# A hybrid decoder layer on eight cores: hand-placed order replaced by a list scheduler, with DMA transposes, tanh gates and a running-sum pooling

## What was changed

The whole program is emitted anew. What it does:

- Every operation is recorded with an assumed cost and a priority number. A list scheduler simulates the engines and two DMA streams (300 bytes per ns) and fixes each engine's order; each product gets a PSUM tile that the scheduler puts in any of the 8 banks. Some operations may go to VectorE, ScalarE or GpSimd as the scheduler finds them free.
- Priorities put the output projection and the pooling input of neighbouring groups beside each other. The sample states go in pairs into groups 1 and 2 (before: one by one at the end of group 2).
- sigmoid(x) becomes (1 + tanh(x/2))/2, with the halves folded into weights and constants; tanh and silu are marked as one table, Ln and Exp as the other.
- Transposes of the groups 1 to 3's inputs, of k, of the recurrence output and of the channel stage's inputs are DMA transposes issued by SyncE. Group 0's inputs stay on TensorE.
- g_mix and g_mlp are multiplied into the loaded weights (8 pieces for each of 9 blocks of w_in and 8 blocks of w_up).
- Pooling over w tokens is one scan (add the new, subtract the old).
- w_up blocks load as their slots become free in group 3, then w_down. The 16-row tiles of the output and down products are packed four to the array; the last tile of `down` is done in halves.

```diff
+SEM = 90.0
+PE_DRAIN = 170.0
+TAB = 1350.0
+RESERVE = 2
 class Prog:
-    def add(self, eng, emit, reads=(), writes=(), dma=False, is_output=False):
+    def add(self, eng, emit, reads=(), writes=(), cost=300.0, dma=0, is_output=False, tab=None, prio=None, after=(), lat=0.0):
...
+    def schedule(self):
...
+                    k = (s - pen if s - pen > fe + 1.0 else fe, op.prio + (TABPEN if pen else 0.0), op.idx)
+                    if cand is None or k < cand[0]:
+                        cand = (k, s, op)
...
+            for t in op.tiles:
+                if t.bank is None:
+                    b = place(t)[1]
+                    t.bank = b
...
+                work = op.dma / 300.0
...
+        def load_block(n, p):
+            i = SLOT[n]
+            casts.append(wcast(wblk[i], w_in[:, C0[n]:C0[n] + 512].rearrange("(k p) n -> p k n", p=128), r_w[i].bufs, 1 << 21, after=after_cast(2)))
...
+                add({"dve": (270, ts), "act": (660, ac), "pool": (650, ts)}, None, reads=[b_pk], writes=[r_w[i].bufs[k]])
...
+        def dma_T(dst, src, rd, wr, nbytes, **kw):
+            add("sp", lambda h: h.dma_start_transpose(out=dst, in_=src), reads=rd, writes=wr, dma=nbytes * 2, cost=600, **kw)
...
-                    act(v2(T1[m][:, dcol:544]), o, AF.Sigmoid, b, r_T1[m].bufs, scale=-1.0)
+            add("act", lambda h: h.activation(out=v2(T1[m][:, dcol:544]), in_=o(), func=AF.Tanh, scale=-0.5), reads=[t], writes=r_T1[m].bufs, cost=c_act(544 - dcol), tab="a")
...
-            while k < w:
...
-                tt(dst[:, lo - 16:528], src[:, lo - off:544 - off], src[:, lo - k - off:544 - k - off], ALU.add, bsrc, bd)
+                add("dve", lambda h: h.tensor_tensor_scan(out=s[:, 0:512], data0=u[:, 32:544], data1=u[:, 32 - w:544 - w], initial=win[:, m:m + 1], op0=ALU.add, op1=ALU.subtract),
+                    reads=bu + [b_win[m]], writes=bs, cost=1300)
...
+                        for k in range(8):
+                            j = k % 4
+                            x = h.matmul(ps[32 * j:32 * j + 16, p.bank, :], lhsT=mT[:, k, c:c + 16], rhs=wo[:, k, hs], start=(k < 4), stop=(k >= 4))
...
+        def load_wup(j):
+            activate(r_wup[j])
+            wcast(wup[j], w_up[:, j * 512:(j + 1) * 512].rearrange("(k p) n -> p k n", p=128), r_wup[j].bufs, 1 << 21)
+            for k in range(8):
+                add("pool", lambda h, k=k: h.tensor_scalar(out=wup[j][:, k, :], in0=wup[j][:, k, :], scalar1=gmlp[:, k:k + 1], scalar2=None, op0=ALU.mult),
...
+            if g > 0:
+                for t in range(4):
+                    at(G - 20 + 2 * t)
+                    out_proj(g - 1, t, None)
...
+            if g in (1, 2):
+                for b in range(4):
+                    pair(4 * (g - 1) + b, G + 52 + 3 * b)
...
+        P.schedule()
         P.emit_all(nc, es)
```

More of the change, by code:

```diff
@@ L23, in __init__ @@
         self.r = []
+class PT(Buf):
+    __slots__ = ("n", "bank", "ops")
+    def __init__(self, name, n=1):
+        super().__init__(name)
+        self.n = n
+        self.bank = None
+        self.ops = []
 class Op:
-    __slots__ = ("eng", "emit", "deps", "sig", "dma", "dsem", "dval", "sigcnt", "prev_same_sem")
+    __slots__ = ("eng", "emit", "deps", "sig", "dma", "dsem", "dval", "sigcnt", "prev_same_sem", "cost", "prio", "tab", "tiles", "kids", "left",
+                 "ready", "fin", "idx", "out", "lat", "wr", "alts")
     def __init__(self, eng, emit, dma):
@@ L79, in add @@
             b.r = []
[L80 to L90, removed]
-        return op
-    def emit_all(self, nc, es):
+        for b in list(reads) + list(writes):
+            if isinstance(b, PT) and op not in b.ops:
+                b.ops.append(op)
+                op.tiles.append(b)
@@ new lines, in add, with offer, bank_free, place @@
+        self.ops.append(op)
+        return op
+    def schedule(self):
+        for op in self.ops:
+            op.left = len(op.deps)
+            op.ready = 0.0
+            for d in op.deps:
+                d.kids.append(op)
+        avail = {e: [] for e in ENGS}
+        free = {e: 0.0 for e in ENGS}
+        table = [None]
+        dfree = [0.0, 0.0]
+        bank_tile = [None] * NBANK
+        left_ops = {}
+        bank_fin = [0.0] * NBANK
+        def offer(op):
+            for e in (op.alts or (op.eng,)):
+                avail[e].append(op)
+        for op in self.ops:
+            for t in op.tiles:
+                left_ops[id(t)] = len(t.ops)
+            if op.left == 0:
+                offer(op)
+        def bank_free(b):
+            t = bank_tile[b]
+            if t is not None and left_ops[id(t)] > 0:
+                return None
+            return bank_fin[b]
+        def place(t):
+            best = None
+            for b in range(NBANK - t.n + 1):
+                fs = [bank_free(b + i) for i in range(t.n)]
+                if any(f is None for f in fs):
+                    continue
+                k = (max(fs), b)
+                if best is None or k < best:
+                    best = k
+            return best
+        want = sorted((op for op in self.ops if op.eng == "pe" and op.tiles), key=lambda o: (o.prio, o.idx))
+        head = [0]
+        done = set()
+        def lowest():
+            while head[0] < len(want) and id(want[head[0]]) in done:
+                head[0] += 1
+            return want[head[0]] if head[0] < len(want) else None
+        def nfree():
+            return sum(bank_free(b) is not None for b in range(NBANK))
+        nleft = len(self.ops)
+        log = []
+        while nleft:
+            pick = None
+            low = lowest()
+            spare = nfree()
+            for e in ENGS:
+                fe = free[e]
+                cand = None
+                for op in avail[e]:
+                    s = max(fe, op.ready)
+                    pen = 0.0
+                    if e == "act" and op.tab is not None and table[0] is not None and op.tab != table[0]:
+                        s += TAB
+                        pen = TAB
+                    ok = True
+                    for t in op.tiles:
+                        if t.bank is None:
+                            p = place(t)
+                            if p is None or (op is not low and spare - t.n < RESERVE):
+                                ok = False
+                                break
+                            s = max(s, p[0])
+                    if not ok:
+                        continue
+                    if op.alts:
+                        mine = s + op.alts[e][0]
+                        if any(max(free[o], op.ready) + op.alts[o][0] < mine - 1.0 for o in op.alts if o != e):
+                            continue
+                    k = (s - pen if s - pen > fe + 1.0 else fe, op.prio + (TABPEN if pen else 0.0), op.idx)
+                    if cand is None or k < cand[0]:
+                        cand = (k, s, op)
+                if cand is not None and (pick is None or cand[1] < pick[1]):
+                    pick = (e, cand[1], cand[2])
+            if pick is None:
+                for e in ENGS:
+                    for op in avail[e][:10]:
+                        print(e, op.prio, [t.name for t in op.tiles], op.emit.__code__.co_firstlineno)
+                print([(t.name, left_ops[id(t)], [(o.eng, o.left, o.prio) for o in t.ops]) for t in bank_tile if t is not None and left_ops[id(t)] > 0])
+            assert pick is not None, "no operation can be placed"
+            s, op = pick[1], pick[2]
+            e = pick[0]
+            for o in (op.alts or (op.eng,)):
+                avail[o].remove(op)
+            op.eng = e
+            if op.alts:
+                op.cost, op.emit = op.alts[e]
+            done.add(id(op))
+            for t in op.tiles:
+                if t.bank is None:
+                    b = place(t)[1]
+                    t.bank = b
+                    for i in range(t.n):
+                        old = bank_tile[b + i]
+                        if old is not None:
+                            for o in old.ops:
+                                if o not in op.deps:
+                                    op.deps.append(o)
+                        elif self.psum_init is not None and self.psum_init not in op.deps:
+                            op.deps.append(self.psum_init)
+                        bank_tile[b + i] = t
+            if op.dma:
+                free[e] = s + op.cost
+                mine, other = (0, 1) if e == "pool" else (1, 0)
+                st = max(dfree[mine], s + op.cost + 1200.0)
+                work = op.dma / 300.0
+                both = min(max(0.0, dfree[other] - st), 2.0 * work)
+                end = st + work + both / 2.0
+                if both > 0.0:
+                    dfree[other] += both / 2.0
+                dfree[mine] = end
+                op.fin = end + 700.0
+            else:
+                free[e] = s + op.cost
+                op.fin = s + op.cost + (PE_DRAIN if e == "pe" else 0.0) + op.lat
```

(150 more changed lines are left out.)

1333 lines of the change are left out of this document (621 added, 712 removed).

## The program it belongs to

```python
h = rmsnorm(x, g_mix);  z = h @ w_in                       # 1024 -> 4608
u, q, f, v, og, ga, gb = split(z)
# branch A: trailing mean over 2/4/8/16 tokens (4 channel groups) minus the token
ya = (pool_mix(u) @ w_pool_per_group * pool_scale) @ w_a
# branch B: gated linear recurrence, 4 heads of 128 x 128
fg = lb + (1 - lb) * sigmoid(f); k = 1 - fg
S_t = diag(fg_t) S_{t-1} + k_t outer v_t;  o_t = S_t^T silu(q_t)
yb = (rmsnorm(o, g_onorm) * silu(og)) @ w_b
x = x + (sigmoid(ga) * ya + sigmoid(gb) * yb) @ w_out
# channel stage
x = x + square(relu(rmsnorm(x, g_mlp) @ w_up)) @ w_down
y = rmsnorm(x, g_final)
# the 16 sample tokens do one step each from given states (16 x 4 x 128 x 128)
```

## The kernel as it stood

| what | before |
| --- | --- |
| time, median of 3 runs | 1141.54 us (1140.91 to 1142.56) |
| profiled execution: span of the slowest core (core 5) | 1146.5 us |
| spans of the eight cores in that execution | 1126.5 to 1146.5 us |
| busy: TensorE, VectorE, ScalarE, GpSimd | 971.7, 441.1, 375.8, 167.3 us |
| TensorE busy in 0 to 150 us | 94.2 of 150 us |
| in 150 to 450 us | 261.7 of 300 us |
| in 450 to 700 us | 184.9 of 250 us |
| in 700 to 1147 us | 430.8 of 447 us |
| DMA moved | 90.64 MB in 57432 packets |
| first instruction of `down` | 729.4 us |

### Profiler output for the unedited kernel

One profiled execution on the slowest core, in us unless ns is written; L12 is line 12 of the kernel. 1 busy time (PEld: TensorE's weight loads), 2 busy tenths in 40 slices (PEclk: granted clock), 3 DMA queues, 4 the chain that ended last, 5 costly groups with the idle time before them and its releaser, 6 DMA issues.

```text
span 1146.5 us, 15310 instructions; the slowest of 8 cores (1126.5 to 1146.5 us)
## 1 busy us (share of the span) xinstructions
PE 971.7 (85%) x5200; PEld 487.1 (42%) x5200; DVE 441.1 (38%) x657; ACT 375.8 (33%) x645; POOL 167.3 (15%) x192
## 2 busy tenths in 40 slices
PE   3693898979889787656689789999999999999997
PEld 1451564434434343222255334444444444478543
DVE  2533453646436553362554244213422342133211
ACT  3255341256314651223433123223322332233222
POOL 1100243003400234234244210000000000000000
PEclk9885687899989899777689899999999999999999
DMA  9970264401032002432368999032003200210021
GB/s 194 143 139 1 56 122 86 149 30 38 19 127 75 20 1 83 148 110 75 96 115 118 183 197 176 3 110 74 1 1 110 74 1 9 85 55 1 1 81 52
DMA packets 57432, 90.64 MB, mean 79 GB/s; under 512 B 2829, under 2 KB 37261, under 8 KB 57340
## 3 DMA queue, kind: packets, MB, share of 16 engines
q0 software_dynamic: 23968, 30.41, 18.2%
q1 hardware_dynamic: 33388, 59.25, 15.6%
HBM read 95.49 MB, written 25.03 MB: 105 GB/s over the span
## 4 chain that ended last, share of the span: by engine, by line
PE 65%; DMA 8%; DVE 8%; ACT 6%; issue 6%; POOL 4%; SPq 1%; DVEq 0%; ACTq 0%; POOLq 0%
PE ps L552 36%; PE ps L1193 21%; PE ps L563 5%; ACT arena L530 5%; DVE arena L533 5%; POOL arena L533 4%; DMA arena<-xp 3%; DMA nhs<-arena 3%; ACT L530 2%; DMA arena<-xs 1%; DVE arena L637 1%; PE ps L575 1%; DVE arena L616 1%; DMA arena<-meta 1%; DVE arena L795 0%
## 5 line engine op out<-in xcount | busy, mean ns | idle before, releaser
L552 PE MATMUL ps<-arena 128*128 128x512 bf16 (+2 forms) x2720 | 527.7, 356 | 28.4 <-ACT arena L530 14.2
L552 PEld LDWEIGHTS ps<-arena 128*128 128x128 bf16 x2720 | 271.3, 102 | 255.6 <-issue 74.2
L530 ACT ACTIVATE arena<-arena 128x1024 bf16<-128x1024 f32 (+7 forms) x249 | 152.7, 627 | 433.0 <-DVE arena L533 127.7
L530 ACT ACTIVATE arena<-ps 128x512 f32<-128x512 f32 (+5 forms) x312 | 181.0, 596 | 316.2 <-PE ps L552 256.9
L1193 PE MATMUL ps<-arena 128*128 128x512 bf16 (+1 forms) x1088 | 235.6, 379 | 7.6 <-DVE arena L533 7.6
L533 DVE TENSOR_TENSOR arena<-ps,arena 128x512 f32<-128x512 f32 (+6 forms) x180 | 137.4, 781 | 214.9 <-DMA arena<-xp 48.3
L533 DVE TENSOR_TENSOR arena<-arena 128x512 bf16<-128x512 f32 (+7 forms) x221 | 161.7, 736 | 136.4 <-ACT arena L530 130.5
L533 POOL TENSOR_TENSOR arena<-arena 128x512 f32<-128x512 f32 (+6 forms) x130 | 137.8, 1074 | 399.3 <-DVE arena L533 242.0
L563 PE MATMUL ps<-arena 128*128 128x512 bf16 (+2 forms) x544 | 153.3, 445 | 33.6 <-POOL arena L533 14.3
L1193 PEld LDWEIGHTS ps<-arena 128*128 128x128 bf16 (+1 forms) x1088 | 105.6, 97 | 137.4 <-issue 9.7
L563 PEld LDWEIGHTS ps<-arena 128*128 128x128 bf16 (+2 forms) x544 | 57.0, 109 | 116.8 <-issue 82.5
(11 more groups left out here) (78 smaller groups left out, 198.4 us busy)
## 6 DMA issues: line engine op xcount, KB each, us to landing
arena<-xp SPq DMA_DIRECT2D x32, 512.0 KB, 6.0
arena<-w_in POOLq DMA_DIRECT2D x9, 1024.0 KB, 16.3
x1d<-arena SPq DMA_DIRECT2D x16, 512.0 KB, 3.7
arena<-w_up POOLq DMA_DIRECT2D x8, 1024.0 KB, 11.0
arena<-x1d SPq DMA_DIRECT2D x16, 512.0 KB, 3.9
y_p<-arena SPq DMA_DIRECT2D x16, 512.0 KB, 2.9
arena<-w_down POOLq DMA_DIRECT2D x4, 1280.0 KB, 36.5
arena<-sth SPq DMA_DIRECT2D x16, 256.0 KB, 3.0
```

What stands on the lines that cost most here:

```text
L530: P.add("act", lambda h: h.activation(out=out, in_=in_, func=func, **kw), reads=reads, writes=writes)
L552: i = h.matmul(ps[:, bb, 0:m], lhsT=wfn(k), rhs=rfn(k, c, m), start=(k == 0), stop=(k == K - 1))
```

## Timing with the edit

Faster: a run takes 13.2% less time than it did.

| what | before | after |
| --- | --- | --- |
| time, median | 1141.22 us (4 runs, 1137.71 to 1142.56) | 991.31 us (4 runs, 989.06 to 1083.02) |
| ratio after to before | | 0.868 (0.866 to 0.870) |
| profiled execution, span of the slowest core | 1146.5 us | 987.5 us (its own time 989.06) |
| busy: TensorE, VectorE, ScalarE, GpSimd | 971.7, 441.1, 375.8, 167.3 us | 873.2, 433.4, 347.3, 291.9 us |

Executions in which one half of the chip's cores ran at a lower granted clock, as in the run after of 1083 us, are left out of every ratio and comparison here; the other three runs after lie between 989.1 and 992.5 us.

A forecast was written before the change was run, and what follows sets the result against it. TensorE bounds from 700 us on; before that it is starved by VectorE, ScalarE and GpSimd chains and loads, and its clock falls. The terms sum to 122 us off 1141.5 us, giving 1020 us, range 960 to 1090.

The forecast's parts named there:

- the first group: First 100 us, 42.6 us lost to idleness at clock 0.84: paced by weight loads, which stay, so 10 us back.
- the way into the channel stage: Switch to the channel stage, where w_down still takes long to land: 10 us back.
- the stretch with the sample tokens: 450 to 550 us: two thirds of 35 idle plus a quarter of 65 busy us come back, 35 us.
- Steady groups: 150 to 450 us: half of the about 25 of each 100 us lost to idleness and clock comes back, 35 us.
- the transposes' term: Transposes leave TensorE: main group is 23.0 us, five of its 34 tiles stay, so 20 us back.
- The tail and the 16-row tile: Down product's last 16-row tile, 13.9 of 235.6 us, packed four to the array, and a shorter tail: 12 us back.
- The way to the slower side: DMA transposes landing tens of us late stall TensorE's fixed order, clock falls toward 0.74: 1175 us; chance of slower 0.08.

## Looking back

### Why the prediction was right, and where its terms were off

The forecast was 1020 us (960 to 1090), clearly faster; 991 us was measured. Its reason was right: in the mixer half TensorE stood idle or at a low granted clock, and interleaving gives that back. **The main cause of the measured 150 us is that the scheduler draws TensorE work forward into the gaps of the recurrence, the gates and the loads.** With that alone taken away (TensorE strictly in priority order, all else new) the kernel took 1137 us. In the traces the idle time of TensorE fell from 175 to 115 us (about 107 with the matmuls that have no record) and the cost of its low clock from 81 to 28 us. That 1137 us is also nearly the time of the kernel before (1141 us) is partly chance: strict priorities lost 66 us in groups 1 and 2 against the order placed by hand, and gained 77 us in the other stretches, where the parts of the change were not tried one by one.

The sum came within 29 us with some luck: the first group and the way into the channel stage were put 33 and 29 us too low, the stretch with the sample tokens 30 us too high.

- *Steady groups: 35 us from the order, and about 20 for transposes in the whole kernel.* 54 us were measured in groups 1 and 2 (125 and 129 us became 100 each, clock 0.89 and 0.93 became 1.00). With 50 of the 62 transposes back on TensorE these groups took 102 and 106 us, so some 46 of the 54 us are not owed to those transposes: the order's term was a little low. With all 62 back the whole kernel took some 13 us more (6 to 20), so the transposes' term was, if anything, high, although it had left out those of k and of the recurrence's output. Only about 20 us of the whole gain come from overlapping neighbouring groups: with a barrier between groups on TensorE the kernel took 1013 us.
- *The first group: 10 us.* This term was mis-sized most: 43 us, 23 of them the clock (0.78 became 0.94) and 20 idleness. The forecast took the stretch as paced by weight loads. But up to the end of group 0's mixer the DMA share was 0.59 before and 0.89 after, so the loads had room. The forecast had read the DMA share of the first 100 us (0.79) for the whole stage; the second 50 us of it were at 0.59, the next 50 at 0.31. Drawing work forward gives only part of this: the end of group 0's mixer came at 198 us before, at 155 us after, and at 172 us with TensorE in strict priority order. Which of the other parts gave those first 26 us was not tried. The clock's part also differs between cores: on cores 0 and 1 of the kernel before, the clock in this stretch was 0.88.
- *Sample stretch in group 3: 35 us.* 5 us were measured. The sample states did fit into groups 1 and 2, which took 100 us each with them, and the gain was taken back by the change itself: 64 scalings of w_up on GpSimd, 1.6 us each, were placed before 0.2 us copies. A copy of a gate held up its multiplication on VectorE, that held a PSUM bank, and TensorE waited 29 us for two such banks, behind 16 scalings each. Left out, the scalings gave back about 40 us (949 to 958 us). The forecast named them as added work and gave them no price in the sum. The Trainium skill, "GPSIMD Engine Reference", section "4.1 Engine selection", says that a one-input operation on GpSimd is "roughly line-rate"; the trace does not bear that out for this form: 1.55 to 1.6 us for 128x512 bfloat16, where VectorE took 0.35 us (median) for the same operation on w_in.
- *The cause inside group 3 is a number, not the amount.* In the kernel with all transposes on TensorE, telling the scheduler the right cost (1600 ns for 650) made it slower, 1031 us against 999 to 1009; GpSimd's order then held 40 scalings in a row before a copy, and TensorE waited 56 us. With the scalings' priority number put behind the gates and sums, all 64 still there, it took 969 to 975 us.
- *Way into the channel stage: 10 us.* 39 us, from the end of group 3's mixer to the first down product (87 to 48 us). Part of it is work moved across the cut: 359 matmuls stand in the stretch before and 230 after. With group 3 together the two gave 44 us against a forecast of 45, if the sample term is counted in. The share of early w_up loads in it was not tried alone.
- *The tail and the 16-row tile: 12 us.* 18 us in the channel stage, the same in the run in strict order. The 64 matmuls of the 16-row tile took 3.6 us of busy time instead of 14.0.
- *The way to the slower side*, late DMA transposes starving TensorE, hardly came: they landed in 3.9 us (median of all 62). The longest took 14.1 us, and one cost TensorE 8.3 us in group 0. It was not far off, though: with the scalings left out, when group 3 ran at a DMA share of 0.98, one transpose of k cost TensorE 12.6 us. A fixed order that waits for a late item was the real danger, and in the new kernel the late item was a GpSimd copy.

What stays open: tanh for sigmoid and the running-sum pooling were not tried alone. The table loads of ScalarE fell only from 32 to 26, at 1.28 us each, on an engine busy a third of the time; that is an argument, not a measurement.

### What to carry to other kernels

Where the engine that bounds a kernel is busy 85% of the time at a lowered clock, look at both losses together, stage by stage: here filling the gaps with work that was ready gave back some 60 to 70 us of idleness and 54 us of clock. A list scheduler is as good as its priorities: a cheap operation that the bounding engine waits for should not have a later number than bulk work on the same queue, and here a right cost did not repair a wrong number. Before a transfer is named as what paces a stage, look at its share over the whole stage, not over the first part.

### What the runs showed of the hardware

The same scaling (128x512 bfloat16, one scalar for each partition) took 348 ns on VectorE and 1560 to 1593 ns on GpSimd (medians), 4.5 times as long, and longer than GpSimd's two-input operation on 128x512 float32 (1096 to 1140 ns on average in four groups of 16). The new kernel's lines for it on w_in (count, min/median/max ns):

```profile
L664 DVE TENSOR_SCALAR arena<-arena x49: 333/348/1185, 20.1 to 107.8; 128x512 bf16<-128x512 bf16 x49
L664 POOL TENSOR_SCALAR arena<-arena x13: 1569/1593/1697, 21.5 to 107.7; 128x512 bf16<-128x512 bf16 x13
```

The 62 DMA transposes (up to 128 rows by 1024 columns of bfloat16) landed 2.2 to 14.1 us after their issue, 3.9 us in the median, most of them beside loads, at a DMA share of 0.45 to 0.9 up to the channel stage. In the kernel without the scalings of w_up, with group 3 at a share of 0.98, they landed 4.1 us after issue in the median and 29.9 us at most. Four 16-row products put side by side took 3.6 us of TensorE for 64 matmuls of 16 rows and 512 columns, where they had taken 14.0.
